# Another order of the places of an expert's tokens among the 64 columns of its tile

### What is the reference?

```python
D_MODEL = 1024; N_GROUPS = 4; EXPERTS_PER_GROUP = 8; N_EXPERTS = 32; TOP_K = 2; D_EXPERT = 256

def hier_moe(h, w_rg, b_rg, w_re, b_re, w_e_in, w_e_out):
    ...
    lg = (hf @ w_rg).astype(jnp.float32) + b_rg.astype(jnp.float32)
    g_sel = jnp.argmax(lg, axis=-1)
    ...
    top_p, top_i = lax.top_k(p_e, TOP_K)
    expert_id = g_sel[:, None] * EXPERTS_PER_GROUP + top_i
    gates = jnp.sum(jax.nn.one_hot(expert_id, N_EXPERTS, dtype=jnp.float32)
                    * (p_g_sel * top_p)[..., None], axis=1)
    out = jnp.zeros((b * t, d), jnp.float32)
    for e in range(N_EXPERTS):
        gu = hf @ w_e_in[e]
        act = jax.nn.silu(gu[:, :D_EXPERT]) * gu[:, D_EXPERT:]
        out = out + gates[:, e:e + 1] * (act @ w_e_out[e]).astype(jnp.float32)
    return out.astype(h.dtype).reshape(b, t, d)

# then: x + hier_moe(rmsnorm(x)), final rmsnorm
```

### What was edited?

`iotile` holds, for each column of a tile, the rank of the token that the column takes. Before, column t takes rank t. After, column 32a + 4b + c (a of 0 and 1, b of 0 to 7, c of 0 to 3) takes rank 4a + 8b + c: ranks 0 to 3 go to columns 0 to 3, ranks 4 to 7 to columns 32 to 35, ranks 8 to 11 to columns 4 to 7, and so on, and ranks 56 to 63 to columns 28 to 31 and 60 to 63. The set of rows that are gathered and scattered, their bytes and all instructions are the same.

```diff
             pool.iota(io4, [[1, NG]], base=0, channel_multiplier=0, allow_small_or_imprecise_dtypes=True).then_inc(zero_ready, 1)
-            pool.iota(iotile, [[1, TILE]], base=0, channel_multiplier=0, allow_small_or_imprecise_dtypes=True).then_inc(zero_ready, 1)
+
+            pool.iota(iotile, [[4, 2], [8, 8], [1, 4]], base=0, channel_multiplier=0, allow_small_or_imprecise_dtypes=True).then_inc(zero_ready, 1)
             pool.iota(colid, [[P, NC]], base=0, channel_multiplier=1, allow_small_or_imprecise_dtypes=True).then_inc(zero_ready, 1)
```

### What does the profiler show before the change?

The page is one execution under the profiler, slowest core; times in us unless marked ns, Lnnn a source line. Parts: engine busy times, 40 slices in busy tenths (PEclk is TensorE's granted clock), DMA queues, the critical chain, the costliest instruction groups (busy, mean ns, idle before and its releaser), DMA issues.

```text
span 716.3 us, 7970 instructions
## 1 busy us (share of the span) xinstructions
PE 583.2 (81%) x3035; PEld 354.3 (49%) x3036; DVE 302.3 (42%) x455; ACT 150.4 (21%) x277; POOL 160.9 (22%) x217
## 2 busy tenths in 40 slices
PE   4999988998999999979999369999777777777700
PEld 2449978996777666634454354344222222222200
DVE  2272999999698446541221741212111111111035
ACT  3022211214233455530111201011101010101012
POOL 3042332340332341130000130212211011100025
PEclk9999999998599999989999679999989798989955
DMA  8504322105005000023974639999999999999273
GB/s 282 147 1 156 99 71 59 31 1 182 1 1 222 14 2 1 0 72 67 402 243 146 214 99 338 396 396 396 395 396 397 395 388 396 383 395 397 80 276 127
DMA packets 74935, 144.39 MB, mean 202 GB/s; under 512 B 6902, under 2 KB 23310, under 8 KB 74903
## 3 DMA queue, kind: packets, MB, share of 16 engines
q1 hardware_dynamic: 70295, 134.78, 52.2%
q0 software_dynamic: 4608, 9.18, 3.5%
HBM read 136.16 MB, written 15.39 MB: 212 GB/s over the span
## 4 chain that ended last, share of the span: by engine, by line
PE 45%; DVE 20%; SPq 18%; DMA 10%; issue 3%; POOL 2%; ACT 2%; DVEq 0%; POOLq 0%; ACTq 0%
DVE big L1442 14%; SPq L499 11%; PE ps L1033 10%; DMA low<-in_w_expert_in 7%; SPq L507 7%; PE ps L1132 7%; PE ps L853 5%; PE ps L947 3%; PE ps L912 3%; PE ps L974 2%; PE ps L1155 2%; PE ps L960 2%; PE ps L891 2%; PE ps L942 2%; PE ps L925 2%
## 5 line engine op out<-in xcount | busy, mean ns | idle before, releaser
L1442 DVE SCALAR_TENSOR_TENSOR big<-low,cwt,big 128x590 f32<-128x590 f32 x120 | 127.0, 1058 | 3.9
L1132 PE MATMUL ps<-big,cw 128*64 128x512 f32 x352 | 86.2, 646 | 25.1 <-DMA big<-in_w_expert_in 21.1
L1695 DVE TENSOR_TENSOR low<-low,ps 128x256 f32<-128x256 f32 x16 | 6.7, 421 | 207.9 <-ACT low L1344 207.9
L891 PE MATMUL ps<-cw_r 128*128 128x288 f32 x256 | 77.1, 301 | 7.2 <-DVE low L1457 6.3
L891 PE MATMUL ps<-low_r,cw_r 128*128 128x288 f32 x256 | 76.7, 300 | 0.0
L891 PE MATMUL ps<-cw_r,big_r 128*128 128x288 f32 x256 | 76.5, 299 | 0.0
L1033 PE MATMUL ps<-cw,low 128*128 128x512 f32 (+1 forms) x160 | 70.7, 602 | 0.7 <-DVE low L1562 0.5
L1132 PEld LDWEIGHTS ps<-big,cw 128*64 128x64 f32 x352 | 28.9, 149 | 81.1 <-issue 81.1
L637 POOL TENSOR_TENSOR big_r<-big,cw_r 128x1024 fp32r<-128x1024 f32 x16 | 40.8, 2555 | 68.2 <-ACT cw_r L1238 68.2
L891 PEld LDWEIGHTS ps<-cw_r 128*128 128x128 f32 x256 | 49.5, 193 | 8.6 <-issue 6.0
L891 PEld LDWEIGHTS ps<-low_r,cw_r 128*128 128x128 f32 x256 | 49.4, 193 | 0.0
(11 more groups left out here) (233 smaller groups left out, 795.9 us busy)
## 6 DMA issues: line engine op xcount, KB each, us to landing
big<-in_w_expert_in SPq DMA_DIRECT2D x22, 2048.0 KB, 19.7
big<-in_w_expert_out SPq DMA_DIRECT2D x22, 1024.0 KB, 15.9
low<-in_w_expert_in SPq DMA_DIRECT2D x10, 2048.0 KB, 19.7
big<-in_w_in SPq DMA_DIRECT2D x20, 512.0 KB, 4.7
low<-in_w_expert_out SPq DMA_DIRECT2D x10, 1024.0 KB, 16.1
cw<-in_w_out SPq DMA_DIRECT2D x1, 4096.0 KB, 13.1
big<-y_dram SPq DMA_DIRECT2D x8, 512.0 KB, 6.7
big<-in_cache_k SPq DMA_DIRECT2D x1, 2048.0 KB, 10.5
```

Source lines behind the costliest of these rows:

```text
L891: mm = pe.matmul(ps[:, 2 * (j % 2) + half, 0:HALF], w[:, k, :], h[:, k, cols], start=k == 0 and m == 0, stop=k == KD - 1 and m == 2)
L1132: mm = pe.matmul(ps[TILE * half:TILE * half + TILE, GU_BANK[s], :], xt[s][:, k, TILE * half:TILE * half + TILE], wi[2 * s + half][:, k, :] ...
L1442: link(dve.scalar_tensor_tensor(conv[:, i, :], u[:, i, j:j + CW], cwt[:, i, j:j + 1], conv[:, i, :], ALU.mult, ALU.add))
```

### What were the times without the change?

| | us |
|---|---|
| median of 3 runs | 720.9 (719.6 to 721.77) |
| the profiled execution: its own time | 718.02 |
| its span in the trace | 716.3 |
| TensorE busy in it | 583.2 (81%) |
| VectorE busy | 302.3 (42%) |
| GpSimd busy | 160.9 (22%) |

### Faster or slower?

New time over old: 1.0146, so slower.

The kernel with the new order took 731.06 us (median; 728.32 to 734.19), against 720.53 us before (four runs, 719.60 to 721.77): a ratio of 1.0146 with a 95% interval of 1.0102 to 1.0191, so 10.5 us or 1.5% slower. The profiled execution took 734.19 us, with a span of 732.5 us.

A forecast was written before the change was run, and what follows sets the result against it. The prediction took the DMA to bound the expert stage; a win of 0.35 us a pair, 4 us in all over eleven bound pairs, with the rest unchanged, gave 717.0 us, range 708 to 725.

The forecast's parts named there:

- what bounds the stage: Expert stage, 460 to 655 us: the DMA bounds it, at 392 to 395 GB/s, with TensorE 0.7 to 0.8 busy.
- the rows join the weights on the DMA: Per pair of experts: 0.57 MB of gathered and scattered rows go over the DMA beside 6.29 MB of weights.
- a slow engine serves columns 28 to 31 and 60 to 63: Expert stage: emptying that engine wins up to 1.3 us a pair; 0.35 us taken, 4 us in all; faster 0.48.
- the other side: Expert stage: equal engines, the fullest rises from about 52 to 64 KB a pair; 5 us more, 726 us; slower 0.27.
- the busy share above 1: DMA, 460 to 655 us: read as no engine idling much, so only 0.35 us of a pair was taken.
- how full the columns are: Expert tiles: 35 tokens on average, so columns 0 to 31 nearly always filled and 35 to 63 mostly empty.
- the first pairs were said to stay: Start of the expert stage: its first pairs keep their time; only eleven bound pairs change.

### Why was the prediction wrong?

**What caused the slowdown.** The new order piles the gathered and scattered rows on few DMA engines, and the weight loads, which share the DMA with them, end late. It fills the same four-column groups of both 32-column blocks of a half first, and the times of all orders tried fit that two such groups share a DMA engine. Counted from the routing of these inputs, the fullest engine then carries 128 rows over the 16 pairs in place of 96, and the engines of columns 28 to 31 and 60 to 63 none in place of 44 and 38. In the stage that the DMA bounds the rate fell from 395 to 369 GB/s (460 to 567 us), TensorE's waits for weights grew from 32.2 to 40.2 us, and the median rose by 10.5 us.

Further kernels bear this out. An order that deals neighbouring ranks to different groups, with 80 rows on the fullest engine, took 717.1 us against 721.8 for the kernel before in the same series (ratio 0.9929, 0.9906 to 0.9953). The new order mirrored, with the same piles at the other end of the columns, took 734.2 us (ratio 1.0162). With the weight loads of pairs 3 to 15 cut to half of the input weights and a sixteenth of the output weights, so that TensorE bounds the stage, the old and the new order both took 12.6 us a pair, and 671.5 and 674.3 us in all.

**How far the count gives the size.** A 4 KB row holds an engine for 0.160 us (the median of its packet records in the trace before), and each row goes in and out. So 32 rows more are 32 x 2 x 0.160 = 10.2 us by estimate, for 10.5 measured, and 16 rows fewer are 5.1 us, for 4.6 (by the medians) or 5.1 (by the ratio). That the fit is so close is partly luck. The 10.5 us that the traces show lie between the weight loads of pair 3 and the end of the loads, and in that stretch only the gathers of pairs 4 to 15 and the scatters of pairs 0 to 13 are issued (in the trace before the stretch is 434.5 to 655.8 us, the gathers of pairs 3 and 4 start at 428.0 and 436.6, the scatters of pairs 13 and 14 at 646.0 and 663.0). With these alone the fullest engine moves 208 rows in or out in place of 158, which is 8.0 us of the 10.5, and with the order that deals the ranks out 129, which is 4.6 us less, for 3.2 in the traces. The place of the loss fits (the fullest engine is not the same one in all three stretches, so the rows do not add up to 50):

```
from the weights of          pair 3 to 6   pair 6 to 11   pair 11 to the end
rows more on the fullest          23            20                 4
by the estimate, us              3.7           3.2               0.6
measured, us                     5.8           3.7               1.1
```

The first pairs have experts of 15 to 34 tokens, of which the old order put 4 rows on the fullest engine in most pairs and the new one 8; behind pair 11 the experts are so full that the old order had 8 as well.

**Right: what bounds the stage, and that the rows join the weights on the DMA.** The prediction read 392 to 395 GB/s at a share above 1, and loads pushed into full queues. The cut loads showed that it is so: 50 us less, and nearly no price for the order.

**Wrong: that a slow engine serves columns 28 to 31 and 60 to 63.** This was the step that carried the sign. The prediction took these columns' engine for the one that the weight loads wait for, gave 0.35 us of a pair or 4 us in all for emptying it, and named the growth of the fullest engine only as the other side. It forecast 717.0 us so. The kernel that emptied these columns took 731.06 us, 10.5 us more than the kernel before. The new order mirrored, with 128 rows on exactly those columns, had a ratio of 1.0162 (1.0112 to 1.0213) to the kernel before, against 1.0146 (1.0102 to 1.0191) for the new order with none there; and the order that deals the ranks out put 64 and 60 rows on them in place of 44 and 38 and was faster. The Trainium skill (DMA: Bandwidth & Descriptors, the table with "DMA engines 7/15") says that engines 7 and 15 are usually slower than the others; no run here shows it, and for this kernel the measurements decide.

**Misread: the busy share above 1, and how full the columns are.** The share was taken to say that no engine idles much. It is a mean over 16 engines in which packets that overlap count each, and it says nothing of how evenly they are loaded: it was 1.04 from 460 to 567 us both in the kernel before, with 96 rows on the fullest engine, and in the order with 80, which was faster. Nor are columns 0 to 31 nearly always filled: 14 of the 32 experts have fewer than 32 tokens. (For 35 tokens the new order fills columns 0 to 18 and 32 to 47, not 0 to 19 and 32 to 46; nothing hangs on it. And the rate from 460 to 655 us goes down to 391 GB/s, not 392.)

**The other side was right in its mechanism and half its size.** It named equal engines and a fullest one that rises from about 52 to 64 KB a pair, over 195 us or eleven pairs, 5 us in all. The rise fits the fullest engine of each pair taken by itself (103 rows before and 128 after over the 16 pairs, or 51.5 and 64 KB a pair in and out). The mis-sized term is the time over which it counts, eleven pairs of sixteen: the first pairs were said to stay, and from the weights of pair 3 to those of pair 6 the new order lost 5.8 of its 10.5 us.

**The mapping of columns to engines.** The Trainium skill (DMA: Bandwidth & Descriptors, "The descriptor swizzle") gives partitions 4b to 4b+3 and 32+4b to 35+4b of a half to one engine, for a transfer to all 128 partitions. These runs agree with it: the time follows the fullest engine under that map (80, 96, 128 rows: 0.9929, 1, 1.0146), and an order with the same piles mirrored costs the same within the noise. Two other maps do not fit. With eight neighbouring columns to an engine, the fullest would have 128 rows in the kernel before and in the new order alike; with column modulo 8, it would have 80 before, 83 in the new order and 94 in the one that was fastest.

**What stays open.** The trace names no engine for a packet, so the piles are inferred from the order and the routing. An engine and the group of SBUF partitions that it serves could not be told apart by these runs; a limit on the side of the partitions would look the same. The estimate leaves 2.5 of the 10.5 us without a named cause.

### What carries over to other kernels?

Where a stage is bound by DMA and small irregular transfers share it with evenly spread ones, count the bytes on the fullest engine, not the sum: here 32 rows more on the fullest engine, in and out 262 KB of 144 MB that the kernel moves, cost 1.5%. Whether to count the fullest engine pair by pair or over the whole stage these runs do not settle. Deal partly filled tiles so that the occupied partitions spread evenly over the engines at every fill (here rank r below 32 to column 4(r mod 8) + (r div 8), and the rest likewise 32 columns further, which took 0.7% off), and count with the real fills, since an average hides the small experts. A mean busy share above 1 tells neither that the engines are evenly loaded nor that rows can be moved for free.

### What did the runs show of the hardware?

The times fit a row of an indirect DMA that stays with the engine of its place when its neighbours are skipped: if skipping levelled the rows over the engines, the three orders could not take 0.9929, 1.0146 and 1.0162 of the kernel before with the same rows. They fit it for gather and scatter alike: in the stretch that grew by 10.5 us, the gathers alone put 18 rows more on the fullest engine (2.9 us by the estimate of 0.160 us a row), the scatters alone 32 (5.1 us), both together 50 (8.0 us). And the place of a row costs nothing measurable as long as TensorE bounds the stage (151.15 us for twelve pairs in either order).
